# One stage for constants, modulation head, norm, features and the q, k, v projection

## The chip, the cores and the metric

The program runs on one core of one Trainium2 chip. A core has TensorE (PE, matmuls and transposes), VectorE (DVE), ScalarE (ACT), GpSimd (POOL) and SyncE (SP, which here issues nearly all DMAs), an on-chip memory SBUF of 128 partitions, and PSUM, into which TensorE writes. The metric is the device time of one execution in microseconds (us); smaller is better.

## The reference

A transformer block of depth 2 on x of 1 x 1024 tokens x 1024 features, in float32. What matters here is the head of the first layer:

```python
cs = jax.nn.silu(c)
mod = cs @ ada_w[l] + ada_b[l]
sh1, sc1, gt1, sh2, sc2, gt2 = [m[:, None, :] for m in jnp.split(mod, 6, -1)]
h = rmsnorm(x, norm_g[l, 0]) * (1.0 + sc1) + sh1
z = h @ mix_in
qb, kb, vb = (t.reshape(B_, S_, N_HEADS_B, HEAD_DIM) for t in jnp.split(z[..., IN_COLS_A:], 3, -1))
qb = rope(qb, pos)
kb = rope(kb, pos)
```

The modulation `mod` has 6 x 1024 numbers for each layer; the first layer's features need the first two sixths, shift and scale. Then follow recurrent and windowed mixers, a gated convolution layer, a Fourier layer and a second gated layer.

## The kernel before

The kernel is a sequence of stages. Each is one block with a program for each engine, and at a block's end all engines meet in a barrier (`Scope.block`). Engines order themselves within a block by semaphores. Every engine executes its own instructions in order, and so does each DMA queue's issuer.

The stages that the change touches are the first five. `make_constants` writes the identity and a head mask. `load_columns` loads 16 small tables row-wise, has TensorE turn them, and DVE copies them into columns. `modulation_head` computes the first four of 24 chunks (512 columns each) of the modulation: SP loads each chunk as two halves of 1 MB; DVE runs, for every chunk, a chain of eight instructions that add one of eight blocks of rows of `ada_w` times silu(c) (line 140; two chunks are interleaved); TensorE adds over the partitions with a column of ones; ACT copies the row and stores it to DRAM. `norm_to_features` loads x (8 tiles of 128 tokens), squares and sums it on ACT, loads shift and scale back as columns, scales x on DVE by the reciprocal root (POOL computes that with a power), has TensorE transpose it (line 301), and makes the features: DVE applies gain and shift (`h32`), ACT rounds to the high part `h_hi`, and POOL and DVE subtract to get the low part `h_lo`.

`project_qkv` multiplies the features with three blocks of weights (q, k, v). Each product is three matmuls (`split_products`, high by high, high by low, low by high). The weights come in 24 tiles through a ring of four (`w_raw`); ACT rounds each to `w_hi`, POOL makes `w_lo` (line 430), and tile n is loaded only when low part n-4 is done. For each block and each of eight token tiles there is one group of 24 matmuls (8 blocks of features), groups being numbered n = 0 to 23. Group n uses PSUM bank n mod 4. After a group of q or k, DVE applies the rotary tables (lines 457 to 464, "rope"), TensorE turns the result (line 478), and ACT stores it.

In the same stage twelve more chunks of the modulation stream through two slots (`ModulationStream`). On SP, chunks 0 to 3 stand behind weight tile 15, and the others behind weight tile 23. Chunk c from the third on is loaded when the chain of chunk c-2 has ended. DVE runs chunk c's chain (line 179) behind rope 2c+1, and TensorE adds it up (line 187) behind group 2c+3. So DVE's order is rope 0, rope 1, chunk 0, rope 2, rope 3, chunk 1 and so on; TensorE's is group 0, group 1, turn 0, group 2, turn 1, group 3, turn 2, sum of chunk 0, group 4.

The two lines that order the sums and chains:

```python
            return 3 + 2 * c if c < 7 else 17 + 3 * (c - 7) // 2
                        if summed_at(c) - 2 == n:
```

## Time and profile before

| | before |
|---|---|
| time, median of 3 runs | 2945.14 us |
| runs | 2944.81, 2945.14, 3172.86 us |
| the profiled execution's own time | 2942.27 us |
| its span, first to last instruction | 2940.4 us |
| TensorE busy | 2632.1 us (90%) |
| DVE, ACT, POOL busy | 1587.1, 1127.0, 943.1 us |
| DMA, mean over the span | 118 GB/s |

The profile is that of one execution. Times are in us from the span's start. A timeline gives, for merged runs of like instructions, start, length, engine, line, operation, what it writes and reads, count, and in brackets the idle time before it with what ended it. "SPq" is a DMA's issue on SP. A busy TensorE is not one at its peak; PEclk is the clock granted to it, 1.00 being 2.4 GHz and 0.50 being 1.2 GHz.

### The profile page before, as it was taken

What the parts mean: (1) busy time and instruction counts of PE and PEld (TensorE: products, weight loads), DVE (VectorE), ACT (ScalarE), POOL (GpSimd) and SP (SyncE); (2) the same over time, 40 slices, a digit from 0 to 9 for tenths busy, and PEclk for the clock granted to TensorE, in tenths of its full rate; (3) what the DMA queues carried; (4) which work ended last, traced back from release to release, by engine and by line L of the source; (5) the groups of instructions that cost most, each with busy time, mean ns of one, the idle gap of its engine ahead of it and who ended that gap; (6) DMA issues with size and microseconds to landing.
All of it is one profiled execution on the core that took longest, in us unless ns stands there. A gap on an engine that the chain in (4) does not pass through costs nothing. (4 is left out here: it accounts for less than half of the span.)

```text
span 2940.4 us, 54937 instructions
## 1 busy us (share of the span) xinstructions
PE 2632.1 (90%) x23160; PEld 2148.2 (73%) x23160; DVE 1587.1 (54%) x2286; ACT 1127.0 (38%) x1791; POOL 943.1 (32%) x645
## 2 busy tenths in 40 slices
PE   2688999796899999996999999999797999999998
PEld 0466755464889888775888888877575888888887
DVE  4565642255565454564655556445745655556445
ACT  1311243353333333343444444445343444444434
POOL 0510212101112111212777772000232677774000
PEclk7899999898999999998999999999798999999999
DMA  5556634602311211322222226643132222225654
GB/s 174 183 198 221 209 129 179 215 21 62 89 46 53 83 46 68 109 73 72 74 85 79 86 86 220 193 157 126 67 108 86 65 86 86 76 82 186 204 186 148
DMA packets 299010, 346.50 MB, mean 118 GB/s; under 512 B 31485, under 2 KB 227290, under 8 KB 298766
## 3 DMA queue, kind: packets, MB, share of 16 engines
q1 hardware_dynamic: 289118, 336.65, 35.3%
q10 hardware_dynamic: 9648, 6.34, 0.7%
q8 instruction: 185, 3.03, 0.4%
q14 instruction: 59, 0.48, 0.0%
HBM read 271.59 MB, written 71.35 MB: 117 GB/s over the span
## 5 line engine op out<-in xcount | busy, mean ns | idle before, releaser
L2835 POOL TENSOR_TENSOR cg_u_lo<-cg_u_raw,cg_u_hi 128x512 fp32r<-128x512 f32 x216 | 328.0, 1526 | 139.2 <-ACT cg_u_hi L2721 139.2
L307 PE MATMUL cg_ps<-m_hi,cg_u_hi 128*128 128x512 f32 x844 | 331.7, 393 | 32.7 <-POOL cg_u_lo L2835 28.4
L309 PE MATMUL cg_ps<-m_hi,cg_u_lo 128*128 128x512 f32 x844 | 330.4, 392 | 0.0
L308 PE MATMUL cg_ps<-m_lo,cg_u_hi 128*128 128x512 f32 x808 | 316.1, 391 | 0.0
L2721 ACT ACTIVATE cg_u_hi<-cg_u_raw 128x512 fp32r<-128x512 f32 x216 | 132.2, 629 | 387.4 <-PE cg_ps L309 235.1
L307 PEld LDWEIGHTS cg_ps<-m_hi,cg_u_hi 128*128 128x128 f32 x844 | 159.9, 189 | 68.0 <-POOL cg_u_lo L2835 29.2
L2885 DVE SCALAR_TENSOR_TENSOR cg_z<-cg_ps,top_conv_f,cg_z 128x1023 f32<-128x1023 f32 x88 | 112.9, 1283 | 137.1 <-ACT cg_z L2745 137.1
L307 PE MATMUL cg_ps<-over_y_tx,cg_u_hi 128*128 128x512 f32 x480 | 186.8, 389 | 0.0
L308 PE MATMUL cg_ps<-over_y_tx,cg_u_hi 128*128 128x512 f32 x480 | 186.8, 389 | 0.0
L309 PE MATMUL cg_ps<-over_y_tx,cg_u_lo 128*128 128x512 f32 x480 | 186.8, 389 | 0.0
L309 PEld LDWEIGHTS cg_ps<-m_hi,cg_u_lo 128*128 128x128 f32 x844 | 159.8, 189 | 33.5
L308 PEld LDWEIGHTS cg_ps<-m_lo,cg_u_hi 128*128 128x128 f32 x808 | 152.9, 189 | 31.7
L2835 POOL TENSOR_TENSOR cg_u_lo<-cg_u_s,cg_u_hi 128x512 fp32r<-128x512 f32 x80 | 103.6, 1295 | 63.6 <-ACT cg_u_hi L2721 63.6
L1752 POOL TENSOR_TENSOR rw_kd<-rw_kd,rw_kx 128x512 f32<-128x512 f32 x16 | 23.6, 1472 | 304.2 <-ACT rw_kd L1700 304.2
L2888 DVE SCALAR_TENSOR_TENSOR cg_z<-cg_ps,top_conv_f,cg_z 128x1023 f32<-128x1023 f32 x88 | 112.9, 1283 | 3.1
L307 PE MATMUL za_ps<-h_hi,za_w_hi 128*128 128x512 f32 x256 | 103.6, 405 | 11.1 <-POOL za_w_lo L1053 11.1
L2745 ACT ACTIVATE cg_z<-cg_ps,top_conv_f 128x1024 f32<-128x1024 f32 x88 | 98.1, 1115 | 20.9 <-DVE cg_ps L2942 11.6
L309 PEld LDWEIGHTS cg_ps<-over_y_tx,cg_u_lo 128*128 128x128 f32 x480 | 90.1, 188 | 18.7
L307 PEld LDWEIGHTS cg_ps<-over_y_tx,cg_u_hi 128*128 128x128 f32 x480 | 90.1, 188 | 18.7
L308 PEld LDWEIGHTS cg_ps<-over_y_tx,cg_u_hi 128*128 128x128 f32 x480 | 90.1, 188 | 18.7
L307 PE MATMUL cg_ps<-over_f_d_hi,cg_a_hi 128*128 128x512 f32 x248 | 97.4, 393 | 6.4 <-DVE cg_a_lo L2904 6.4
L309 PE MATMUL za_ps<-h_hi,za_w_lo 128*128 128x512 f32 x256 | 100.7, 393 | 0.0
(468 smaller groups left out, 6492.2 us busy)
## 6 DMA issues: line engine op xcount, KB each, us to landing
cg_u_raw<-in_ffn_up SPq DMA_DIRECT2D x88, 512.0 KB, 5.4
cg_u_raw<-in_ffn_down SPq DMA_DIRECT2D x64, 512.0 KB
qkv_mw<-in_ada_w SPq DMA_DIRECT2D x12, 2048.0 KB
over_f_d_raw<-in_ffn_down SPq DMA_DIRECT2D x48, 512.0 KB
scr_act<-cg_z SPq DMA_DIRECT2D x44, 512.0 KB, 2.7
mod_w<-in_ada_w SPq DMA_DIRECT2D x8, 1024.0 KB
za_w_raw<-in_mix_in SPq DMA_DIRECT2D x16, 512.0 KB, 4.9
za_out<-in_ada_w SPq DMA_DIRECT2D x8, 1024.0 KB
```

Source lines behind the costliest of these rows:

```text
L307: nc.tensor.matmul(out, a_hi, b_hi, start=first, stop=False)
L308: nc.tensor.matmul(out, a_hi, b_lo, start=False, stop=False)
L309: return nc.tensor.matmul(out, a_lo, b_hi, start=False, stop=last)
L1752: TT_(kd[g][:, :, :], kd[g][:, :, :], kx[g][:, :, :], ALU.mult).then_inc(f_kd[g], 1)
L2721: A(u_hi[:, n % RING], source(g, i), ACT.Copy).then_inc(uhi_done, 1)
L2745: A(z[:, x, :], both(g, x), ACT.Copy, scale=conv_cols[:, 1, g + x * FT:g + x * FT + 1]).then_inc(mid_done, 1)
L2835: G.tensor_tensor(u_lo[:, n % RING], source(g, i), u_hi[:, n % RING].bitcast(F32), ALU.subtract).then_inc(ulo_done, 1)
L2885: V.scalar_tensor_tensor(z[:, x, 1:S], both(g, x)[:, 0:S - 1], conv_cols[:, 0, c:c + 1], z[:, x, 1:S], ALU.mult, ALU.add).then_inc(left_do ...
L2888: V.scalar_tensor_tensor(z[:, x, 0:S - 1], both(g, x)[:, 1:S], conv_cols[:, 2, c:c + 1], z[:, x, 0:S - 1], ALU.mult, ALU.add).then_inc(con ...
```

## The change

The five stages become one block, `features_and_qkv`. The kernel keeps all of x on chip (`x`, and transposed `xt`), in the place that `h_hi` and `h_lo` take later.

SP loads c, six tiles of x, the columns (19 now: two parts of the modulation's bias and the norm's weights are new among them), two more tiles of x, and then the four head chunks as halves through the stream's two slots; a half of chunk 2 or 3 waits until the same half of the chunk two before it has been read. Behind them come the weights, and the rotary tables behind the fourth weight tile.

ACT squares x tile by tile, takes the root itself (`Sqrt`; POOL's power is gone), and copies the transposed tile out of PSUM one tile later. DVE inverts the root and scales x, tile by tile, all eight ahead of the first head chunk. The chains of the head chunks are one after the other, the first link without the bias. TensorE sums a chunk straight into columns in PSUM (four matmuls), DVE adds the bias there, and no row goes to DRAM for them.

The features are made a block of 1024 tokens at a time: DVE makes `h32` from `xt`, ACT makes `h_hi` from `xt` as well, and DVE makes all of `h_lo`. TensorE multiplies the first four token tiles of q with the feature blocks as they come: for each of the first six blocks all four tiles, and then for each tile the last two blocks. The four groups keep their numbers 0 to 3. The turns and the chunk sum that stood between them now come behind all four. From group 4 on the loop is as before.

```diff
-def modulation_head(nc, c, ada_w, ada_b, mod_d, consts):
...
-def norm_to_features(nc, name, x_src, norm_row, mod_row, at, consts, h_hi, h_lo):
...
-def project_qkv(nc, mix_in, h_hi, h_lo, consts, rope_cos, rope_sin, qk_d, v_d, ada_w, ada_b, mod_d):
+def features_and_qkv(nc, x_src, cond, mix_in, columns, x, xt, h_hi, h_lo, consts, rope_cos, rope_sin, qk_d, v_d, ada_w, ada_b, mod_d):
...
+        HEAD_ORDER = [("x", t) for t in range(TT)] + [("w", j, half) for j in range(HEAD) for half in range(2)]
...
                 if c < 2:
                     sp.wait_ge(ms.pad_clear, 1)
+                    sp.wait_ge(row_done, HEAD * KT)
...
-            sp.dma_start(cos[:, :, :], rope_cos.rearrange("(t p) e -> p t e", p=P)).then_inc(tab_loaded, 16)
-            sp.dma_start(sin[:, :, :], rope_sin.rearrange("(t p) e -> p t e", p=P)).then_inc(tab_loaded, 16)
+            def head_chunk(j, half):
+                k = slice(half * KH, (half + 1) * KH)
+                if j >= 2:
+                    sp.wait_ge(row_done, (j - 2) * KT + (half + 1) * KH)
+                sp.dma_start(ms.w[:, j % 2, k], ada_w[0].rearrange("(t p) (e n) -> e p t n", p=P, n=CHUNK)[j][:, k]).then_inc(head_loaded[j][half], 16)
+
+            sp.dma_start(ccol[:, :], cond.rearrange("o (t p) -> p (o t)", p=P), allow_slow_non_contiguous=True).then_inc(c_loaded, 16)
+            for n, (kind, *at) in enumerate(HEAD_ORDER):
+                if kind == "w":
+                    head_chunk(*at)
+                else:
+                    sp.dma_start(x[:, at[0], :], x_src[at[0] * P:(at[0] + 1) * P, :]).then_inc(x_loaded[at[0]], 16)
+                if n == 5:
+                    for i, (src, _) in enumerate(columns):
+                        sp.dma_start(rows[0:sizes[i], i, :], src).then_inc(cols_loaded[i], 16)
             for n in range(NC * KT):
                 cb, k = divmod(n, KT)
                 if n >= R:
                     sp.wait_ge(lo_done, n - R + 1)
                 sp.dma_start(w_raw[:, n % R, :], w_v[k, :, 4 * WA + cb * WA:4 * WA + (cb + 1) * WA]).then_inc(raw_loaded[n % R], 16)
+                if n == R - 1:
+                    sp.dma_start(cos[:, :, :], rope_cos.rearrange("(t p) e -> p t e", p=P)).then_inc(tab_loaded, 16)
+                    sp.dma_start(sin[:, :, :], rope_sin.rearrange("(t p) e -> p t e", p=P)).then_inc(tab_loaded, 16)
...
+            def square(t):
+                act.wait_ge(x_loaded[t], 16)
+                if t:
+                    act.wait_ge(ss_done, t)
+                A(sq[:, :], x[:, t, :], ACT.Square, accum_out=ss[:, t:t + 1]).then_inc(ss_done, 1)
+                act.wait_ge(ss_done, t + 1)
+                A(root[:, t:t + 1], ss[:, t:t + 1], ACT.Sqrt, scale=1.0 / D, bias=eps[:, :]).then_inc(root_done, 1)
+
+            def evict(t):
+                act.wait_ge(xs_turned, t + 1)
+                A(xt[:, :, t * P:(t + 1) * P], x_bank(t), ACT.Copy).then_inc(xt_done, 1)
+
+            def feature_high(f):
+                act.wait_ge(gain_done, 1)
+                act.wait_ge(shift_done, 1)
+                A(h_hi[:, f, :], xt[:, f, :], ACT.Identity, scale=gain[:, f:f + 1], bias=shift[:, f:f + 1]).then_inc(fhi_done, 1)
...
-            split(0)
+            act.wait_ge(c_loaded, 16)
+            A(sig[:, :], ccol[:, :], ACT.Sigmoid).then_inc(sig_done, 1)
+            act.wait_ge(eps_set, 1)
+            for t in range(TT):
+                square(t)
+                if t:
+                    evict(t - 1)
+            evict(TT - 1)
+            for k in range(R):
+                weight_high(0, k)
+            act.wait_ge(xt_done, TT)
+            for f in range(KT):
+                feature_high(f)
+                if f + R < KT:
+                    weight_high(0, f + R)
             split(1)
...
+            nc.gpsimd.memset(ident[:, :], 0.0).then_inc(zeroed, 1)
+            nc.gpsimd.memset(eps[:, :], RMS_EPS).then_inc(eps_set, 1)
+            pool.wait_ge(zeroed, 1)
+            nc.gpsimd.affine_select(out=ident[:, :], in_=ident[:, :], compare_op=ALU.not_equal, fill=1.0, base=0,
+                                    pattern=[[-1, P]], channel_multiplier=1).then_inc(ident_set, 1)
+            for n in range(NC * KT):
+                cb, k = divmod(n, KT)
+                pool.wait_ge(hi_done, n + 1)
+                nc.gpsimd.tensor_tensor(w_lo[:, cb % 2, k, :], w_raw[:, n % R, :], w_hi[:, cb % 2, k, :].bitcast(F32),
+                                        ALU.subtract).then_inc(lo_done, 1)
...
+            def head_rows(j, half):
+                dve.wait_ge(head_loaded[j][half], 16)
+                acc = ms.acc[:, j % 2, :]
+                for k in range(half * KH, (half + 1) * KH):
+                    w = ms.w[:, j % 2, k, :]
+                    if k:
+                        dve.wait_ge(row_done, j * KT + k)
+                        V.scalar_tensor_tensor(acc, w, silu[:, k:k + 1], acc, ALU.mult, ALU.add).then_inc(row_done, 1)
+                    else:
+                        if j >= 2:
+                            dve.wait_ge(chunk_summed, j - 1)
+                        V.tensor_scalar(acc, w, silu[:, 0:1], None, ALU.mult).then_inc(row_done, 1)
+            def scale_x(t):
+                dve.wait_ge(root_done, t + 1)
+                V.reciprocal(rstd[:, t:t + 1], root[:, t:t + 1]).then_inc(rstd_done, 1)
+                dve.wait_ge(rstd_done, t + 1)
+                V.tensor_scalar(x[:, t, :], x[:, t, :], rstd[:, t:t + 1], None, ALU.mult).then_inc(xs_done, 1)
+            def copy_columns():
+                dve.wait_ge(cols_turned, len(columns))
+                for i, (_, dst) in enumerate(columns):
+                    V.tensor_copy(dst, pt[:, 0, starts[i]:starts[i] + sizes[i]]).then_inc(cols_copied, 1)
+            def feature_low(f):
+                dve.wait_ge(h32_done, f + 1)
+                dve.wait_ge(fhi_done, f + 1)
+                V.tensor_tensor(h_lo[:, f, :], h32[:, f % 4, :], h_hi[:, f, :].bitcast(F32), ALU.subtract).then_inc(flo_done, 1)
...
+                else:
+                    dve.wait_ge(chunk_summed, HEAD)
...
+            for n, (kind, *at) in enumerate(HEAD_ORDER):
+                if kind == "w":
+                    head_rows(*at)
+                else:
+                    scale_x(*at)
+                if n == 11:
+                    copy_columns()
+            dve.wait_ge(chunk_summed, HEAD)
+            dve.wait_ge(cols_copied, len(columns))
+            V.tensor_tensor(shift[:, :], mps[:, 0, 0:KT], shift_b[:, :], ALU.add).then_inc(shift_done, 1)
+            V.tensor_tensor(scale[:, :], mps[:, 0, KT:2 * KT], scale_b[:, :], ALU.add).then_inc(scale_done, 1)
+            dve.wait_ge(scale_done, 1)
+            V.scalar_tensor_tensor(gain[:, :], scale[:, :], 1.0, g[:, :], ALU.add, ALU.mult).then_inc(gain_done, 1)
+            dve.wait_ge(gain_done, 1)
+            dve.wait_ge(xt_done, TT)
+            for f in range(KT):
+                if f >= 4:
+                    dve.wait_ge(flo_done, f - 3)
+                V.tensor_scalar(h32[:, f % 4, :], xt[:, f, :], gain[:, f:f + 1], shift[:, f:f + 1], ALU.mult, ALU.add).then_inc(h32_done, 1)
+                if f:
+                    feature_low(f - 1)
+            feature_low(KT - 1)
             dve.wait_ge(tab_loaded, 32)
+            dve.wait_ge(flo_done, KT)
...
+            def turn_x(t):
+                pe.wait_ge(ident_set, 1)
+                pe.wait_ge(xs_done, t + 1)
+                if t >= 2:
+                    pe.wait_ge(xt_done, t - 1)
+                for f in range(KT):
+                    ins = nc.tensor.transpose(x_bank(t)[:, f, :], x[:, t, f * P:(f + 1) * P], ident[:, :])
+                ins.then_inc(xs_turned, 1)
+            def sum_chunk(j):
+                pe.wait_ge(ones_set, 1)
+                pe.wait_ge(row_done, (j + 1) * KT)
+                for i in range(CHUNK // P):
+                    at = j * (CHUNK // P) + i
+                    ins = nc.tensor.matmul(mps[:, 0, at:at + 1], ms.acc[:, j % 2, i * P:(i + 1) * P], ones[:, :], start=True, stop=True)
+                ins.then_inc(chunk_summed, 1)
...
+            def product(cb, t, k):
+                n = cb * TT + t
+                return split_products(nc, ps[:, n % 4, :], h_hi[:, k, t * P:(t + 1) * P], h_lo[:, k, t * P:(t + 1) * P],
+                                      w_hi[:, cb % 2, k, :], w_lo[:, cb % 2, k, :], k == 0, k == KT - 1)
+            for n, (kind, *at) in enumerate(HEAD_ORDER):
+                if kind == "x":
+                    turn_x(*at)
+                elif at[1]:
+                    sum_chunk(at[0])
+                if n == 9:
+                    turn_columns()
+            for k in range(KT - 2):
+                pe.wait_ge(flo_done, k + 1)
+                pe.wait_ge(lo_done, k + 1)
+                for t in range(4):
+                    product(0, t, k)
+            for t in range(4):
+                for k in (KT - 2, KT - 1):
+                    pe.wait_ge(flo_done, k + 1)
+                    pe.wait_ge(lo_done, k + 1)
+                    ins = product(0, t, k)
+                ins.then_inc(mm_done, 1)
             for cb in range(NC):
...
-                    for k in range(KT):
-                        ins = split_products(nc, ps[:, n % 4, :], h_hi[:, k, t * P:(t + 1) * P], h_lo[:, k, t * P:(t + 1) * P],
-                                             w_hi[:, cb % 2, k, :], w_lo[:, cb % 2, k, :], k == 0, k == KT - 1)
-                    ins.then_inc(mm_done, 1)
+                        for k in range(KT):
+                            ins = product(cb, t, k)
...
-def load_columns(nc, groups, consts):
...
-def make_constants(nc, consts):
...
-        load_columns(nc, groups, consts)
-        modulation_head(nc, a["c"], a["ada_w"], a["ada_b"], scr["mod"], consts)
+        for v, n in ((a["ada_b"][0, 0:D], "shift_b"), (a["ada_b"][0, D:2 * D], "scale_b"), (a["norm_g"][0, 0], "norm_g")):
+            groups.append((v.rearrange("(m p) -> m p", p=P), consts[n][:, :]))
...
+                o = Scope(nc, octx, "over_h0")
+                x, xt = o.sb("x", [P, TT, D]), o.sb("xt", [P, KT, S])
...
-            norm_to_features(nc, "n0", x0, a["norm_g"][0, 0], scr["mod"][0], 0, consts, h_hi, h_lo)
-            project_qkv(nc, a["mix_in"], h_hi, h_lo, consts, tab["rope_cos"], tab["rope_sin"], scr["qk"], scr["v"],
-                        a["ada_w"], a["ada_b"], scr["mod"])
+            features_and_qkv(nc, x0, a["c"], a["mix_in"], groups, x, xt, h_hi, h_lo, consts, tab["rope_cos"],
+                             tab["rope_sin"], scr["qk"], scr["v"], a["ada_w"], a["ada_b"], scr["mod"])
...
```

## Rows read from the trace of the kernel before

**Rows 1.** The page's first line.
```profile
span 2940.4 us, 54937 instructions
```
**Rows 2.** Stretches: length, busy PE PEld DVE ACT POOL, PEclk, DMA share, GB/s.
```profile
0.00:11.50 11.50, 4.30 (x16) 2.85 (x16) 1.87 (x19) 0.00 (x0) 0.70 (x6) 1.00 0.06 16
11.50:49.50 38.00, 6.99 (x8) 0.66 (x8) 23.58 (x35) 3.84 (x6) 0.00 (x0) 0.91 0.62 222
49.50:67.00 17.50, 0.00 (x0) 0.00 (x0) 0.42 (x3) 9.19 (x16) 1.75 (x2) 0.53 0.73 241
67.00:91.00 24.00, 11.21 (x64) 8.94 (x64) 20.51 (x28) 10.10 (x16) 16.58 (x12) 0.78 0.00 0
91.00:108.50 17.50, 0.00 (x0) 0.00 (x0) 0.91 (x1) 5.67 (x9) 9.93 (x9) 0.50 0.68 182
```
**Rows 3.** Timeline of PE: products 1 and 25, first turn, group 4.
```profile
108.54 0.79 PE L307 MATMUL qkv_ps<-qkv_w_hi,h_hi 128*128 128x512 f32 x1 [24.06 <-POOL qkv_w_lo L430]
...
115.69 0.39 PE L307 MATMUL qkv_ps<-qkv_w_hi,h_hi 128*128 128x512 f32 x1
...
121.14 0.60 PE L478 MATMUL qkv_pt<-top_ident,qkv_rot 128*128 128x128 f32 x4
...
134.47 0.50 PE L307 MATMUL qkv_ps<-qkv_w_hi,h_hi 128*128 128x512 f32 x1
```
**Rows 4.** Timeline: first constants, the issues of x, the first square.
```profile
0.73 0.20 POOL L547 MEMSET top_ident<- 128x128 f32 x1 [0.29 <-POOLq L3562]
...
50.08 3.83 SPq L232 DMA_DIRECT2D n_x<-in_x  x8
...
53.80 1.06 ACT L243 ACTIVATE n_sq<-n_x 128x1024 f32<-128x1024 f32 x1 [5.78 <-DMA n_x<-in_x]
```
**Rows 5.** A later norm's timeline; groups by line (busy, mean ns): scaling, table loads.
```profile
1339.45 1.06 ACT L1974 ACTIVATE early_yb<-early_w 128x1024 f32<-128x1024 f32 x1 [3.63 <-DVE early_w L2045]
...
1340.64 0.29 ACT L1976 ACTIVATE mo_t_ms<-mo_t_ss,mo_t_eps 128x1 f32<-128x1 f32 x1
1340.96 0.16 DVE L2017 RECIPROCAL mo_t_rstd<-mo_t_ms 128x1 f32<-128x1 f32 x1 [1.59 <-ACT mo_t_ms L1976]
...
1354.52 1.97 PE L2056 MATMUL mo_pt<-top_ident,early_yb 128*128 128x128 f32 x8 [10.94 <-ACT early_yb L1982]
...
L280 DVE TENSOR_SCALAR n_x<-n_x,n_rstd 128x1024 f32<-128x1024 f32 x8 | 5.4, 746 | 1.8 <-POOL n_rstd L253 1.8
...
L1968 ACT ACT_TABLE_LOAD x2 | 2.6, 1283 | 0.0
```
**Rows 6.** Timeline of DVE: the chain of stream chunk 0.
```profile
123.41 0.74 DVE L179 SCALAR_TENSOR_TENSOR qkv_macc<-qkv_mw,top_silu,qkv_mb 128x512 f32<-128x512 f32 x1
124.18 5.48 DVE L179 SCALAR_TENSOR_TENSOR qkv_macc<-qkv_mw,top_silu,qkv_macc 128x512 f32<-128x512 f32 x7
```
**Rows 7.** Groups by line: a subtraction of 1024 columns on DVE, weight lows on POOL.
```profile
L2902 DVE TENSOR_TENSOR over_f_d_lo<-cg_u_raw,over_f_d_hi 128x1024 fp32r<-128x1024 f32 x38 | 46.5, 1225 | 75.6 <-ACT over_f_d_hi L2759 75.6
...
L430 POOL TENSOR_TENSOR qkv_w_lo<-qkv_w_raw,qkv_w_hi 128x512 fp32r<-128x512 f32 x24 | 31.0, 1321 | 58.7 <-ACT qkv_w_hi L383 58.4
```
**Rows 8.** Timeline of a later stage: POOL and DVE side by side.
```profile
1348.11 2.34 POOL L2039 TENSOR_TENSOR m_lo<-m_f,m_hi 128x1024 fp32r<-128x1024 f32 x1 [9.82 <-ACT m_hi L1986]
1348.17 3.36 DVE L2045 TENSOR_TENSOR early_w<-early_w,early_bon 128x1024 f32<-128x1024 f32 x1
```
**Rows 9.** Timelines of SP, DVE and PE around chunk 4 of the stream.
```profile
175.03 0.43 SPq L169 DMA_DIRECT2D qkv_mw<-in_ada_w  x1
...
185.13 0.75 DVE L179 SCALAR_TENSOR_TENSOR qkv_macc<-qkv_mw,top_silu,qkv_mb 128x512 f32<-128x512 f32 x1 [9.96 <-DMA qkv_mb<-in_ada_b]
...
191.54 0.69 DVE L457 TENSOR_TENSOR qkv_rc<-qkv_ps,qkv_cos 128x512 f32<-128x512 f32 x1
...
193.73 1.11 PE L478 MATMUL qkv_pt<-top_ident,qkv_rot 128*128 128x128 f32 x4 [8.67 <-DVE qkv_rot L464]
...
197.47 0.40 PE L309 MATMUL qkv_ps<-qkv_w_hi,h_lo 128*128 128x512 f32 x1
```

277 lines of the change are left out of this document (57 added, 220 removed).

## The prediction

> **What bounds the kernel now.** I read the page's span first [rows 1], then the busy time by stage for the first 110 us [rows 2], then the timeline of each of those stages. The rest of the kernel is TensorE's: from the first q, k, v product on, matmuls follow each other, and every stage ends in a barrier of all engines. Whatever makes the first products start earlier therefore shortens the end by the same amount, as long as the work behind them keeps its order.
>
> Ahead of the first product [rows 2] show stages that don't overlap. Constants and columns (0 to 11.5 us) load hardly anything. The modulation head (to 49.5) moves 222 GB/s while DVE is busy 23.6 of 38 us; ACT and POOL do next to nothing, and x is not touched. The norm's first part (to 67) moves x at 241 GB/s with DVE idle. The features (to 91) move nothing at all. Then the weights of q are fetched, with TensorE's granted clock at 0.50, its 1.2 GHz level [rows 2], and the first product starts at 108.54, after 24 us of waiting for a weight's low part [rows 3]. The first 24 products take 7.15 us, the next 24 take 5.45 (0.227 each), so the start at the low level costs 1.7 us. Group n=4 of the products starts at 134.47 [rows 3]. I compare before and after at this point, since from there both kernels run the same loop with the same queues.
>
> **The change, part by part.** Four stages and their barriers become one, and what remains is a chain that I follow in absolute time.
>
> *x and its norm.* The first block's engines start at 0.73 [rows 4]; SP has only the conditioning vector ahead of x, so x's first issue is at about 1.2. From issue to the first square took 3.72 (50.08 to 53.80) [rows 4]: x tile 0 is there at 4.9. SP then issues 19 column loads ahead of the last two x tiles. At x's own 0.48 an issue (3.83 for eight [rows 4]) they cost at most 9.1 us of SP's queue; the last tile is then issued by 14 and there by 20, and ACT wants it at about 25. They cost nothing while ACT is slower than that, and up to 3 us if it is not.
>
> On ACT a tile costs square plus square root, 1.48 us from start to end (1339.45 to 1340.93), then a copy out of PSUM, at the square's 1.06 [rows 5]. From the root, the reciprocal and the scaling on DVE (0.2 plus 0.75) and eight transposes (1.97 in a burst after idle time) lead to that copy: 3.05 us with the hand-overs [rows 5]. ACT executes square t, root t, copy t-1 in order. Two tiles so take 3.05 + 2.5 = 5.5, or 2.75 a tile. Tile 0's root ends at 4.9 + 1.48 + 1.28 for one table load = 7.7, tile 1's at 9.3, tile 2's at 13.3 (the first copy waits for its transposes), tile 7's at 13.3 + 5 x 2.7 = 26.8. Scaled: 27.8. With transposes twice as fast ACT alone would set 2.5 a tile: 1.8 us less. I take the slow value, since here too TensorE comes from idle time.
>
> The square root needs its table. [rows 5] have only two loads, of 1.28, at the line of the roots, which serves four residuals of eight tiles with squares between, so square and root share a table; I count one load here. One more comes in the next stage ahead of its first tanh: 0 to 1.3, and I take 0, as ACT waits there for TensorE's products. The Trainium skill, ScalarE: Activation LUTs, "What ACT_TABLE_LOAD costs", gives 2.66 us for a switch with its drain; by that the sum would be 1.4 us longer. The rows show only the 1.28.
>
> *Head rows.* They stand behind the eighth scaling in DVE's queue. A link of the chain costs 0.783 (seven in 5.48 [rows 6]), and the first is now a product by a scalar at half the scaling's width, about 0.4: 5.9 a chunk, 23.6 for four. DVE's 23.6 us in the old head [rows 2] say that the rows themselves get no faster; they only stop waiting in a stage of their own. Between them are 19 column copies, 3.0 us at the reciprocal's 0.16 [rows 5]; they overlap, I take 1.7. The first two chunks have landed in time: 222 GB/s at a DMA share of 0.62 [rows 2] is 358 when busy, so x and chunk 0 (6.3 MB) are there at 22, chunk 1 at 28, wanted at 34. The third and fourth chunk's halves are asked for as soon as a half is read, 10 us ahead. With four of POOL's weight lows alongside (0.5) the rows end at 53.6.
>
> *Gain.* The old way was store, barrier, load: x's issue at 50.08 [rows 4], no features until 67 [rows 2]. Now four matmuls into columns (half a burst of transposes is the nearest: 0.6 to 1.0, and a hand-over) and three tiny DVE instructions (0.16 to 0.2 each) give 1.9: 55.5.
>
> *Features and first products.* DVE makes two h32 tiles and the first low part, 0.75 + 0.75 + 1.22 [rows 5, 7], with hand-overs; the first product starts at 58.4. Weights are there: their loads are issued at about 40, behind the last head chunk. From here TensorE takes 2.7 us for the 12 products of a feature tile, DVE 1.97, so TensorE sets the pace. 96 products at 0.227 are 21.8, with the start at the low level 1.7: end at 81.9.
>
> POOL's weight lows now run beside DVE's features. [rows 8] show such a pair: POOL 2.34, and the DVE sum beside it 3.36, where a plain one of that size costs 1.22 [rows 7]. So a low of 1.32 can hold DVE for its whole time. Eight of them fall into the features. Only what makes the last two features later than TensorE wants them counts: 0 to 3 us. I take 1.5: 83.4.
>
> *The new stall.* All four first groups now end together, in the last 4.1 us. DVE's order is rope 0, rope 1, modulation chunk 0, rope 2, and TensorE needs rope 2 ahead of group 4. Chunk 0 has to be there. SP issues it behind weight tile 15, which waits for weight low 12, and ACT comes to those tiles only after the eight feature highs (8 x 1.1 and four casts from 55.5, then four lows at 1.32 [rows 7]): issue at 73.4, or 76.4 with POOL held up; I take 75. A chunk was usable 10.1 us after its issue (175.03 to 185.13) [rows 9]; at 85.1, then, against 83.6 when DVE comes free. Its rows take 6.25 [rows 6], rope 2 takes 2.1 (191.54 to the turn at 193.73) [rows 9]: 93.5. TensorE has idled over 8 us. After the like stall of before (8.67) it needed from 193.73 to 197.02 (two products ahead of 197.47) for one turn, two sums and the slow first products [rows 9]. So 3.4 more: group 4 at full pace at 96.9.
>
> **Sum.** 134.5 - 96.9 = 37.6 us. The profiled span of 2940.4 becomes 2902.8, its own run 2942.3 becomes 2904.7. The median of the runs is 2945.1, 2.9 over that run; against it I predict 2907.5.
>
> **Rivals.**
> - *POOL waits for DVE.* In [rows 8] the later of the two waits a whole instruction. If each of the eight lows waits one DVE subtraction (1.22), the last comes 9.8 later than 73.4, chunk 0 is usable at 93, group 4 runs at 105: 29 us won, 2916. For it: [rows 8]. Against: there POOL came first and DVE paid, who has slack here. The Trainium skill, SBUF — State Buffer, "Who interferes with whom", says that whichever issues first gets the shared pair of ports for the whole instruction and the other blocks fully; the trace agrees, with 3.36 for 1.22.
> - *TensorE stays slow.* If DVE falls behind in the features, TensorE gets gaps and may stay at 1.2 GHz: 96 products at twice 0.227 are 43.6 us, end at 102, group 4 at 114: 20 us won, 2925. For it: 3.36 + 0.75 a feature is more than 2.7. Against: POOL has about one low for every two DVE instructions.
> - *The later stall goes too.* The 8.67 us [rows 9] wait for chunk 4. If the other start brings that chunk ahead, 46 us are won: 2899. Against: the chunk stands behind weight tile 23, which waits for group 8, as before.
> - *Chunk 0 comes so late that all is lost.* Its place is SP's queue behind weight tile 15. Each us that it is usable after 85.1 costs one, and the kernel is slower than before once that is past 122.7, when each of the eight lows takes 4.7 us longer than in the sum; at 6.6 it gives 2960. Against: the worst pair [rows 8] adds 2.1, and that for a low of twice the size.
>
> **Chances.** The forecast (30 to 45 us won) 0.72; POOL waits 0.14; TensorE slow 0.07; later stall gone 0.05; slower 0.02. The likeliest gives 2907.5. Its own unknowns (transposes 1.8, tables 2.7, pairs 0 to 3, chunk 0's issue 3, x up to 3) make some 7 us either way; the range reaches to the first rival and towards the third: 2895 to 2921. The 2% that a measurement of this kernel can tell from no change are 59 us. No case reaches that alone: without the new stall 49 us would be won, without the later one 46: faster by more 0.03, within 0.96, slower 0.01.
>
> **What would show it.** Right: the eighth scaling near 28, the first product near 58, TensorE idle some 8 us ahead of group 4 with DVE's rope as the releaser, group 4 near 97, and unchanged lengths of all later stages. A table load at every square, more than 3 us a tile on ACT, or head rows that wait for their loads would break the first steps; a first product past 65 breaks the sum. POOL lows of over 2 us with chunk 0 past 90 mean the first rival; a granted clock at half through all of the first 96 products means the second. A later stage that grows by what was won would break the claim that the first product sets the end.

## The result, and the profile after

The changed kernel took 2924.74 us (median of four runs, 2921.21 to 2928.92) against 2946.61 for the kernel before, a ratio of 0.9926 with a 95% interval of 0.9908 to 0.9943. That is 21.9 us won where 37.6 were predicted, and the time lies 3.7 us above the range. By two per cent it is no change, as said. One run of before, 3172.86 us, was disturbed; the 2946.61 still counts it, and without it the median of before is 2945.14 and 20.4 us are won.

The profiled execution has a span of 2923.6 us, 16.8 less than before [rows 1]. Its stretches (length, busy PE PEld DVE ACT POOL, PEclk, DMA share, GB/s), against [rows 2]:

```profile
5.00:28.00 23.00, 12.47 (x56) 10.41 (x57) 7.42 (x17) 18.86 (x32) 0.00 (x0) 0.78 0.94 344
28.00:57.00 29.00, 8.86 (x51) 8.38 (x51) 27.73 (x51) 3.54 (x5) 6.37 (x4) 0.54 0.77 235
57.00:62.00 5.00, 1.84 (x8) 1.78 (x8) 2.91 (x7) 2.36 (x3) 0.53 (x1) 0.50 0.02 5
62.00:91.00 29.00, 25.65 (x97) 19.73 (x98) 27.64 (x22) 13.50 (x18) 22.64 (x12) 0.90 0.64 208
91.00:103.00 12.00, 4.20 (x16) 1.82 (x15) 11.39 (x19) 1.79 (x3) 0.00 (x0) 0.67 0.57 189
```

The stages of before now overlap: x is loaded and normed until 28, the head's rows run until 57, features and first products until 91, and then a stretch follows in which TensorE is busy for 4.20 of 12 us. The timelines show the points that the prediction named (start, length, engine, line; in brackets the idle time before and what ended it): the first square and the eighth scaling; the last two head chunks and POOL's weight lows beside the second; gain; first product; features with and without a low beside them; chunk 0's load, its rows, the turn that waits; and the next stage, which began at 275.83 before.

```profile
5.45 1.06 ACT L264 ACTIVATE over_rope_sq<-over_h_x 128x1024 f32<-128x1024 f32 x1 [2.03 <-DMA over_h_x<-in_x]
...
27.16 0.76 DVE L364 TENSOR_SCALAR over_h_x<-over_h_x,qkv_rstd 128x1024 f32<-128x1024 f32 x1
...
41.91 5.54 DVE L354 SCALAR_TENSOR_TENSOR qkv_macc<-qkv_mw,top_silu,qkv_macc 128x512 f32<-128x512 f32 x7
47.37 1.50 DVE L358 TENSOR_SCALAR qkv_macc<-qkv_mw,top_silu 128x512 f32<-128x512 f32 x1
48.91 8.19 DVE L354 SCALAR_TENSOR_TENSOR qkv_macc<-qkv_mw,top_silu,qkv_macc 128x512 f32<-128x512 f32 x7
...
46.96 6.37 POOL L340 TENSOR_TENSOR qkv_w_lo<-qkv_w_raw,qkv_w_hi 128x512 fp32r<-128x512 f32 x4 [45.49 <-ACT qkv_w_hi L252]
...
59.39 0.17 DVE L406 SCALAR_TENSOR_TENSOR qkv_gain<-qkv_scale,top_norm_g 128x8 f32<-128x8 f32 x1
...
62.31 0.80 PE L131 MATMUL qkv_ps<-qkv_w_hi,h_hi 128*128 128x512 f32 x1 [3.23 <-DVE h_lo L374]
...
66.09 1.77 DVE L412 TENSOR_SCALAR over_rope_h<-over_h_xt,qkv_gain,qkv_shift 128x1024 f32<-128x1024 f32 x1
67.78 2.31 DVE L374 TENSOR_TENSOR h_lo<-over_rope_h,h_hi 128x1024 fp32r<-128x1024 f32 x1
70.02 0.80 DVE L412 TENSOR_SCALAR over_rope_h<-over_h_xt,qkv_gain,qkv_shift 128x1024 f32<-128x1024 f32 x1
70.74 1.21 DVE L374 TENSOR_TENSOR h_lo<-over_rope_h,h_hi 128x1024 fp32r<-128x1024 f32 x1
...
61.48 7.54 POOL L340 TENSOR_TENSOR qkv_w_lo<-qkv_w_raw,qkv_w_hi 128x512 fp32r<-128x512 f32 x4 [8.14 <-ACT qkv_w_hi L252]
71.48 15.63 POOL L340 TENSOR_TENSOR qkv_w_lo<-qkv_w_raw,qkv_w_hi 128x512 fp32r<-128x512 f32 x8 [2.47 <-ACT qkv_w_hi L252]
...
79.21 0.38 SPq L96 DMA_DIRECT2D qkv_mw<-in_ada_w  x1
...
91.25 0.74 DVE L106 SCALAR_TENSOR_TENSOR qkv_macc<-qkv_mw,top_silu,qkv_mb 128x512 f32<-128x512 f32 x1
...
99.84 1.12 PE L473 MATMUL qkv_pt<-top_ident,qkv_rot 128*128 128x128 f32 x4 [7.80 <-DVE qkv_rot L435]
100.89 1.86 PE L114 MATMUL qkv_mps<-qkv_macc,top_ones 128*1 128x512 f32 x2
...
245.77 1.00 SPq L613 DMA_DIRECT2D za_w_raw<-in_mix_in  x2
```

Two losses stand against the forecast. The first lies here: beside POOL's lows each DVE instruction takes about 1 us more (1.77 for 0.80, 2.31 for 1.21), and the first four groups end at 90.9 in place of 83.4. The second lies in stages that nobody touched. The next stage begins 30.06 us earlier (275.83 - 245.77), but the end comes only 16.8 earlier: from there on the kernel before takes 2664.6 us (2940.4 - 275.83) and the changed one 2677.8. The first three stages behind q, k, v and the first gated layer, in the kernel before and then in the changed one (same columns):

```profile
275.80:563.60 287.80, 253.70 (x960) 170.97 (x960) 121.41 (x111) 85.71 (x86) 57.95 (x25) 0.95 0.51 179
563.60:713.10 149.50, 136.34 (x2176) 94.55 (x2176) 75.75 (x224) 76.52 (x165) 8.19 (x4) 0.96 0.27 72
713.10:1205.90 492.80, 429.81 (x12032) 414.62 (x12032) 265.77 (x488) 177.77 (x384) 96.20 (x74) 0.93 0.23 64
...
1363.80:2072.90 709.10, 679.21 (x2992) 560.58 (x2992) 386.10 (x446) 311.62 (x456) 319.95 (x229) 0.98 0.37 121
```

```profile
245.70:537.90 292.20, 258.40 (x960) 174.30 (x960) 121.34 (x111) 88.27 (x88) 58.46 (x25) 0.93 0.51 176
537.90:693.60 155.70, 142.99 (x2176) 99.31 (x2176) 75.72 (x224) 76.30 (x165) 8.24 (x4) 0.91 0.24 70
693.60:1186.50 492.90, 430.99 (x12032) 416.44 (x12032) 263.65 (x488) 177.81 (x384) 96.16 (x75) 0.92 0.23 64
...
1343.70:2055.60 711.90, 681.97 (x2992) 562.62 (x2992) 386.23 (x446) 311.72 (x456) 320.94 (x229) 0.97 0.38 120
```

In the first two the counts of TensorE's instructions are the same and DVE's time is the same within 0.1, but TensorE's busy time grows by 4.7 and 6.7 us, and its granted clock falls from 0.95 and 0.96 to 0.93 and 0.91. The same instructions run for longer at the 1.2 GHz level: behind q, k, v the granted clock stands at 0.50 for 224.0 us in the kernel before and for 268.0 in the changed one. Only ACT has more to do there, two table loads in the next stage (88 instructions for 86); they are not the cause, since rope, below, has them too and takes 287.3 us for that stage. Of the 13.2 us, the first two stages hold 10.6; 2.8 more lie behind the recurrence, in the first gated layer (711.9 against 709.1).

### The profile page after: what moved, and what is told of

Read it like the earlier page. It is cut to its first block and busy times, and to the rows that moved or that the text cites. A ratio compares the mean times of both kernels' runs of the same rounds, so it can differ in the third digit from the quotient of the medians.

```text
span 2923.6 us, 54896 instructions
## 1 busy us (share of the span) xinstructions
PE 2653.4 (91%) x23187; PEld 2169.9 (74%) x23187; DVE 1601.9 (55%) x2293; ACT 1136.1 (39%) x1798; POOL 935.1 (32%) x632
## 5 line engine op out<-in xcount | busy, mean ns | idle before, releaser
L131 PE MATMUL cg_ps<-m_hi,cg_u_hi 128*128 128x512 f32 x844 | 332.0, 393 | 32.7 <-POOL cg_u_lo L2794 28.4
L2704 ACT ACTIVATE cg_z<-cg_ps,top_conv_f 128x1024 f32<-128x1024 f32 x88 | 98.1, 1115 | 20.9 <-DVE cg_ps L2901 11.6
L132 PE MATMUL za_ps<-h_lo,za_w_hi 128*128 128x512 f32 x256 | 102.4, 400 | 0.0
```

Source lines behind the costliest of these rows:

```text
L131: nc.tensor.matmul(out, a_hi, b_hi, start=first, stop=False)
L132: nc.tensor.matmul(out, a_hi, b_lo, start=False, stop=False)
L2704: A(z[:, x, :], both(g, x), ACT.Copy, scale=conv_cols[:, 1, g + x * FT:g + x * FT + 1]).then_inc(mid_done, 1)
```

## The experiments

Unless it says otherwise, an edit is made to the changed kernel. "Rest" is the time from the next stage's first row to the end, in the profiled execution. In brackets stands the part of a time in which TensorE's granted clock was 0.50, added up from the trace. Each kernel has one trace, and not all were run side by side; the ratios are to runs of before beside them.

| kernel | median us | ratio to before, 95% interval | next stage begins | that stage (at 0.50) | rest (at 0.50) |
|---|---|---|---|---|---|
| before | 2946.61 | 1 | 275.8 | 287.8 (28.4) | 2664.6 (224.0) |
| changed | 2924.74 | 0.9926, 0.9908 to 0.9943 | 245.8 | 292.2 (39.6) | 2677.8 (268.0) |
| after_again | 2923.85 | 0.9922, 0.9905 to 0.9940 | 245.5 | 292.3 (39.7) | 2674.9 (258.3) |
| late3 | 2922.70 | 0.9922, 0.9908 to 0.9937 | 250.2 | 289.8 (33.2) | 2672.1 (248.0) |
| hold1 | 2916.38 | 0.9898, 0.9883 to 0.9913 | 248.7 | 292.0 (39.5) | 2666.9 (240.0) |
| hold2 | 2917.95 | 0.9909, 0.9892 to 0.9925 | 249.5 | 290.4 (34.4) | 2665.2 (238.3) |
| before_late | 2944.94 | 1.0002, 0.9993 to 1.0012 | 276.8 | 287.2 (26.9) | 2665.6 (231.0) |
| hold_before | 2949.85 | 1.0007, 0.9997 to 1.0018 | 278.4 | 291.7 (39.1) | 2667.0 (243.5) |
| nolow | 2912.41 | 0.9888, 0.9869 to 0.9908 | 238.4 | 292.4 (39.8) | 2668.3 (248.2) |
| rope | 2901.52 | 0.9847, 0.9832 to 0.9862 | 230.2 | 287.3 (26.3) | 2662.9 (231.0) |
| rope_dvelow | 2914.25 | 0.9894, 0.9878 to 0.9911 | 241.3 | 291.3 (38.7) | 2673.8 (247.0) |
| rope_inter | 2893.70 | 0.9824, 0.9808 to 0.9839 | 223.7 | 287.3 (27.9) | 2669.8 (239.5) |
| best | 2905.76 | 0.9871, 0.9852 to 0.9890 | 232.3 | 291.5 (38.9) | 2670.9 (244.0) |
| best2 | 2891.96 | 0.9818, 0.9802 to 0.9835 | 217.3 | 291.7 (39.2) | 2667.8 (237.5) |

**nolow: what POOL's lows cost DVE.**

```diff
+            nc.gpsimd.memset(w_lo[:, 0, :, :].bitcast(F32), 0.0).then_inc(low_clear, 1)
+            pool.wait_ge(low_clear, 1)
             for n in range(NC * KT):
                 pool.wait_ge(hi_done, n + 1)
+                if n < KT:
+                    pool.sem_inc(lo_done, 1)
+                    continue
```

> The changed kernel without POOL's weight lows of q: their tiles are set to zero during x, and the counter goes on when the high part is there (the low parts of q's weights are left out of the products). Theory (POOL and DVE share their way to memory, so that each low holds DVE up for about 1.1 us): the fourth head chunk's seven links take 5.5 in place of 8.2, the first product starts near 58.5 in place of 62.3, every DVE instruction of the features takes 0.80 or 1.21, and the first four groups end near 82 to 84 in place of 90.9; DVE is no longer what TensorE waits for there. Rival (DVE is late by its own count of instructions and hand-overs): the first product starts past 61, and the groups end past 89.

DVE's fourth chunk, gain, first product, POOL's first lows of all, DVE's last low parts beside them, and the first turns of the finished groups:

```profile
47.12 0.48 DVE L364 TENSOR_SCALAR qkv_macc<-qkv_mw,top_silu 128x512 f32<-128x512 f32 x1
47.64 5.54 DVE L360 SCALAR_TENSOR_TENSOR qkv_macc<-qkv_mw,top_silu,qkv_macc 128x512 f32<-128x512 f32 x7
...
55.48 0.17 DVE L412 SCALAR_TENSOR_TENSOR qkv_gain<-qkv_scale,top_norm_g 128x8 f32<-128x8 f32 x1
...
58.41 0.80 PE L131 MATMUL qkv_ps<-qkv_w_hi,h_hi 128*128 128x512 f32 x1 [3.24 <-DVE h_lo L380]
...
67.58 12.44 POOL L346 TENSOR_TENSOR qkv_w_lo<-qkv_w_raw,qkv_w_hi 128x512 fp32r<-128x512 f32 x8 [62.66 <-ACT qkv_w_hi L253]
...
69.34 4.54 DVE L380 TENSOR_TENSOR h_lo<-over_rope_h,h_hi 128x1024 fp32r<-128x1024 f32 x2
...
83.02 1.14 PE L479 MATMUL qkv_pt<-top_ident,qkv_rot 128*128 128x128 f32 x8
...
93.27 1.12 PE L479 MATMUL qkv_pt<-top_ident,qkv_rot 128*128 128x128 f32 x4 [9.11 <-DVE qkv_rot L441]
94.32 1.86 PE L114 MATMUL qkv_mps<-qkv_macc,top_ones 128*1 128x512 f32 x2
```

The theory holds, and the rival (DVE late by its own work) falls. With POOL quiet until 67.58 the stage runs near to the prediction's sum: gain at 55.65 (55.5 predicted), first product at 58.41 (58.4), groups at 83.0 (83.4). Group 4 starts at 96.11 at the low level, which is worth a start at 97.3 at full pace (96.9). That it comes so near is in part luck: the sum had 2.0 us for lows that cost nothing here, and gain takes 0.6 and the 96 products 1.1 longer than in the sum. One expectation missed: the last three DVE instructions of the features are slow here too (1.86, and 4.54 for two), beside POOL's lows of the second block, but TensorE does not wait for them. In the changed kernel it waited for DVE's low parts four times (6.3 us in all) and never for a weight, so the loads that also come earlier here are not what won. The next stage begins 7.3 us earlier than in the changed kernel, though DVE's links and features are the same instructions. The wait ahead of the turn grows to 9.11, since the groups end before DVE has done chunk 0; 1.22 of it is chunk 0's load.

**rope: the new stall and the old one.**

```diff
-            return 3 + 2 * c if c < 7 else 17 + 3 * (c - 7) // 2
+            return (5, 7, 9, 11, 13, 15, 16, 17, 18, 20, 21, 23)[c]
```

> The changed kernel, with the modulation chunks 0 to 6 summed two product groups later (5, 7, 9, 11, 13, 15, 16 for 3, 5, 7, 9, 11, 13, 15), so that DVE does ropes 2 and 3 ahead of chunk 0's rows. Theory (chunk 0 stands ahead of rope 2): TensorE's wait of 7.80 us ahead of group 4 goes and group 4 begins near 95 in place of 102.7; chunk 4 is wanted two groups (11 us) later, so that its stall of 8.7 us goes too, and the next stage begins near 230 in place of 245.8. Rival (the wait only moves): rope 4 comes late behind chunk 0 in the same way, TensorE idles 5 us or more ahead of the fifth group's turn, and the next stage begins past 240. What the later stages make of the earlier start is not forecast to better than 10 us.

The first three turns, the turn that waits later, and the next stage's first row; then, apart, that later turn in the changed kernel:

```profile
91.38 1.03 PE L473 MATMUL qkv_pt<-top_ident,qkv_rot 128*128 128x128 f32 x8
93.08 0.66 PE L473 MATMUL qkv_pt<-top_ident,qkv_rot 128*128 128x128 f32 x4 [0.67 <-DVE qkv_rot L435]
...
146.50 1.12 PE L473 MATMUL qkv_pt<-top_ident,qkv_rot 128*128 128x128 f32 x4 [2.44 <-DVE qkv_rot L435]
...
230.20 1.00 SPq L613 DMA_DIRECT2D za_w_raw<-in_mix_in  x2
```

```profile
163.13 1.12 PE L473 MATMUL qkv_pt<-top_ident,qkv_rot 128*128 128x128 f32 x4 [8.69 <-DVE qkv_rot L435]
```

The wait ahead of group 4 is all but gone (7.80 has become 0.67), and the later one has become 2.44: of the 16.5 us in two waits for a rope in the changed kernel 3.1 are left. The next stage begins 15.6 us earlier, as expected (near 230), and the kernel is 23 us faster than the changed one by the medians. What goes beyond the 15.6 lies, by the profiles, in the later stages (2662.9 us for 2677.8, with 231.0 at the low level for 268.0), and the edit was not made for that. The rival fell: rope 4 behind chunk 0 is not late, since two whole groups of products cover it.

**late3, before_late, after_again: the later stages.** late3 holds SP's first load back behind three memsets, before_late does so in the head of before with a shorter one, after_again is the changed kernel itself.

```diff
+            for i in range(3):
+                V.memset(rc[:, :, :], 0.0).then_inc(late, 1)
+                dve.wait_ge(late, i + 1)
...
+            sp.wait_ge(late, 3)
             sp.dma_start(ccol[:, :], ...
```

> The changed kernel, with its first loads held back behind three memsets of 128 x 1024 (about 3 us in all); nothing else differs. Theory A (where the later stages fall to the 1.2 GHz clock depends on the instant at which they begin): the time from the first row of the next stage to the end, 2677.8 us in the changed kernel and 2664.6 before, comes out otherwise by 3 us or more, either way, and the rows of granted clock 0.50 behind that point lie elsewhere in the work. Rival B (the changed kernel costs its later stages some 13 us by itself, by memory or by addresses): it stays at 2677.8 within 1.5, and the span is 2923.6 + 3 = 2926.6. Rival C (chance from execution to execution): spans of equal kernels differ by as much as 13 us.

> The kernel before, with the head's first load held back behind one memset of 128 x 512 (about 0.6 us). Theory A (the instant at which the later stages begin decides where they fall to 1.2 GHz): the time from the first row of the stage behind q, k, v to the end, 2664.6 us, changes by 3 us or more. Rival B (it is the changed kernel's own doing): 2664.6 within 1.5, and the time grows by 0.6 or by nothing.

> The changed kernel once more, for its later stages and for its spread. In the first six traces the time from the next stage's first row to the end was 2664.5 and 2665.5 (before and before_late), 2662.8 (rope), 2668.3 (nolow), 2672.1 (late3) and 2677.7 (the changed kernel), for the same instructions. Theory A (it depends on the instant at which the later stages begin against the instants at which the granted clock changes, and that differs from execution to execution): this trace gives another value than 2677.7 by 3 us or more, with the first stage at 245.5 again, and the median of more runs comes down from 2924.7 towards 2917 to 2921. Rival B (something of the changed kernel lengthens its later stages by about 10 us): 2674 to 2682 again, and a median of 2923 to 2927.

late3 began its next stage 4.4 us later and was no slower: the rest took 2672.1, 5.7 less than 2677.8, with the same work. So rival B's 2677.8 within 1.5 fails. before_late changed nothing (2665.6), where theory A asked for 3 us. after_again came out as rival B had it: 2674.9 is 2.9 less than 2677.8, just under the 3 that theory A asked for, and its median did not come down (2923.85). Rival C, chance, can't be put aside for single traces: the ten runs of the changed kernel lie between 2914.36 and 2929.02 us, at mean granted clocks from 0.947 (the two fastest) to 0.941, and 45 runs of the kernel before between 2940.06 and 2952.93. So each theory has a miss. By the medians the changed kernel loses 8 to 10 of its 30 us in the later stages both times, and yet not by the work that it does, since rope, with the same new code, shows 2662.9 us there.

**hold1, hold2, hold_before: the same work, begun a little later.**

```diff
...
+            hold(nc, (512,))      # hold2: (1024,)
             project_and_prepare(nc, a["mix_in"], ...
```

`hold` is an empty stage: one memset on DVE and the closing barrier.

> The changed kernel, with an empty stage between q, k, v and the next one (one memset of 128 x 512 on DVE and the barrier that closes a stage, about 1.5 us); all work is the same. In ten traces the next stage, with the same instructions each time, took 287.2 to 287.8 us (before, before_late, rope, rope_inter) or 291.3 to 292.4 (the changed kernel twice, nolow, rope_dvelow, best), late3 289.8; in the long ones the granted clock stood at 0.50 near 170, 194 and 211 us behind the stage's first row, in the short ones for 6.8 us near 206 or less. Theory A (only the instant at which the stage begins against the instants of change decides): this stage comes out at 287 to 290 in place of 292.2, and the stages behind q, k, v at 2663 to 2672 in place of 2677.7 and 2674.9, so that the whole is no slower than the changed kernel in spite of the wait. Rival B (the changed kernel's own memory traffic or addresses lengthen it): 292 again, 2675 to 2678 behind it, and the whole 1.5 us longer.

> As hold1, with a memset of 128 x 1024, about 0.5 us more. Theory A: again another length of the next stage than 292.2, between 287 and 290, and 2663 to 2672 behind q, k, v. Rival B: 292 and 2675 to 2678, the whole 2 us longer than the changed kernel.

> The kernel before, with the same empty stage ahead of the stage behind q, k, v as hold1; all work is the same. hold1 began its next stage 3.1 us later than the changed kernel and was 7 us faster. Theory A (the instant decides, and the changed kernel had an unlucky one, the kernel before a lucky one at 2664.5): here the stages behind it take 2664 to 2675, no less than before, and the whole is 3 to 10 us longer than the kernel before. Rival D (an empty stage ahead of the next one helps by itself, whatever the instant, as by settled transfers): the whole is shorter here too, by 3 us or more, near 2941.

The stages behind it in hold1 (columns as above):

```profile
248.70:540.70 292.00, 258.61 (x960) 174.37 (x960) 121.42 (x111) 88.28 (x88) 58.01 (x25) 0.93 0.51 176
540.70:691.60 150.90, 137.51 (x2176) 96.13 (x2176) 75.76 (x224) 76.50 (x165) 8.19 (x4) 0.94 0.25 72
691.60:1181.60 490.00, 428.23 (x12032) 413.53 (x12032) 263.68 (x488) 177.69 (x384) 96.18 (x74) 0.93 0.23 65
```

One and the same step of the attention stage in the changed kernel, and then in hold1:

```profile
567.81 1.97 PE L1208 MATMUL att_t<-top_ident,att_pr 128*128 128x128 f32 x8
569.71 1.23 PE L1194 MATMUL att_s<-att_k,att_qp 64*128 64x256 f32 x4
```

```profile
571.07 1.09 PE L1221 MATMUL att_t<-top_ident,att_pr 128*128 128x128 f32 x8
572.09 0.70 PE L1207 MATMUL att_s<-att_k,att_qp 64*128 64x256 f32 x4
```

The next stage begins 2.9 us later than in the changed kernel, and the kernel ends 8 us sooner: the rest takes 2666.9 in place of 2677.8, in hold2 2665.2. Against the kernel before of the same runs the two win 30.6 and 29.0 us by the medians, the changed kernel, which was not run beside them, 20.4 to 21.9 and 20.9. The intervals of the ratios overlap (0.9883 to 0.9913 and 0.9892 to 0.9925 against 0.9908 to 0.9943), so the size of what came back is not settled. All eight runs of the two took at most 2919.16 us, eight of the ten of the changed kernel more. The expectation missed the place: the first of the later stages stayed at 292.0 in hold1. What came back came in the attention stage (150.9 for 155.7; its transposes take 1.09 in place of 1.97), in the recurrence (490.0 for 492.9) and behind it. In hold_before the same empty stage gave nothing: the rest took 2667.0, 2.4 more than before, and the median is 2.3 above that of before. So it does not help by itself where nothing was lost; the 3 to 10 us that theory A asked for did not come either.

What the length of the next stage goes with can be read. It has 26.3 to 28.4 us at 0.50 in the four traces of 287.2 to 287.8 us, 33.2 and 34.4 in late3 and hold2, and 38.7 to 39.8 in the eight of over 291. The first rise of the granted clock to 1.00 behind the stage's first row comes after 10.22 to 12.05 us in the six shorter ones, and after 12.14 to 13.51 in the eight long ones. The stretch from 11.9 to 13.0 us behind that row, in the changed kernel and in rope, both with TensorE busy throughout (columns as above):

```profile
257.67:258.77 1.10, 1.10 (x4) 0.81 (x4) 0.86 (x2) 0.00 (x0) 0.00 (x0) 0.50 1.05 388
```

```profile
242.10:243.20 1.10, 1.10 (x7) 0.89 (x6) 1.06 (x2) 0.00 (x0) 0.00 (x0) 1.00 1.05 387
```

So in this stage theory A, that the place of the clock's changes against the stage's start decides, agrees with all fourteen traces, if by little at the edge (12.05 against 12.14). It is an agreement read afterwards, and for this stage alone.

**rope_dvelow, rope_inter, best, best2: towards a faster kernel.** rope_dvelow is rope with q's eight weight lows on DVE, each behind a feature low. rope_inter is rope with half chunks of the head between pairs of x tiles. best is both, and best2 is best with ACT's order changed.

```diff
 # rope_dvelow: DVE, in the features
                     feature_low(f - 1)
+                    weight_low(f - 1)
...
 # rope_inter
+        for q in range(4):
+            HEAD_ORDER += [("x", 2 * q), ("x", 2 * q + 1), ("w", q // 2, q % 2)]
...
 # best2: ACT, in the features
-                if f + R < KT:
-                    weight_high(0, f + R)
+                if R - 1 <= f < KT - 1:
+                    weight_high(0, f + 1)
```

> The kernel rope, with the eight weight lows of q on DVE, one behind each feature low, in place of POOL. Theory (a low costs DVE more while POOL does it than when DVE does it itself): by half of the feature low's 1.21 a weight low of half its size takes 0.6 on DVE; the head rows run at 5.54 for seven links throughout, the first product starts near 59, a feature takes 0.8 + 1.2 + 0.6 = 2.6 on DVE, below TensorE's 2.7, so that the first four groups end near 84 in place of 89.8 and the next stage begins near 224 in place of 230.0. Rival (the ring of four weight tiles becomes the limit, low to load to high to low): TensorE waits for weight lows 4 to 7 and the groups end past 88.

> The kernel rope, with the head's half chunks between pairs of x tiles (x0, x1, half, x2, x3, half and so on) in SP's and DVE's order, and the columns loaded behind the fourth half. Theory (DVE idles two thirds of the x phase, and TensorE, ACT and the loads leave room): rows end near 45 in place of 55.9, bounded by 12.6 MB at 358 GB/s = 35 us from 4 on and the last half's rows behind it; gain near 48, and the next stage begins near 220 in place of 230.0. Rival (a half chunk of 3 us on DVE holds up scaling, transposes and ACT's copies, so that the x phase grows by what it takes in): the eighth scaling comes past 36, rows end past 51, and the next stage begins past 225.

> rope, with both: the weight lows of q on DVE and the half chunks between pairs of x tiles. Theory: the gains add up, about 6 and 10 us, and the next stage begins near 214; with 2663 to 2672 for the later stages the whole comes to 2879 to 2889. Rival: with the rows ended sooner the weights' loads and highs come too late for the first features, and one of the two gains is lost: next stage past 220.

> The kernel best, with ACT's highs of weight tiles 4 to 7 each moved two places back, behind feature highs 3 to 6 (before: behind feature highs 0 to 3). Theory (in rope_dvelow and best each feature high stood in ACT's queue behind a weight high that waited for its load, 6.4 us a feature in place of 2.6, and that load waited for the low that DVE had just done): the features take 2.6 each, the first four groups end near 76 and the next stage begins near 215, against 223.5 in rope_inter and 232.0 in best; with 2663 to 2674 behind it the whole comes to 2880 to 2891. Rival (tile 4's load itself is too late): TensorE waits over 5 us for weight lows, and the next stage begins past 220.

rope_dvelow's next stage begins 11 us later than rope's, where it was to begin 6 earlier. A weight low takes 0.68 on DVE and the head's rows run at full pace, as expected, but ACT shows a ring:

```profile
62.78 0.63 ACT L252 ACTIVATE qkv_w_hi<-qkv_w_raw 128x512 fp32r<-128x512 f32 x1 [5.71 <-DMA qkv_w_raw<-in_mix_in]
63.32 1.23 ACT L275 ACTIVATE h_hi<-over_h_xt,qkv_shift,qkv_gain 128x1024 fp32r<-128x1024 f32 x1
69.14 0.63 ACT L252 ACTIVATE qkv_w_hi<-qkv_w_raw 128x512 fp32r<-128x512 f32 x1 [4.60 <-DMA qkv_w_raw<-in_mix_in]
```

ACT executes in order, and each feature high stands behind a weight high that waits for a load, which waits for the low that DVE has just done: 6.4 us a feature. That is the rival's loop, with ACT's order as its last link. best has the same loop (232.3 in place of 214). best2 takes ACT out of it: ACT's first four feature highs run together, the first product starts at 50.71, TensorE waits for a weight low just once (3.9), and the next stage begins at 217.3 (215 expected). rope_inter began it at 223.7 (220 expected): its eighth scaling comes at 28.61, 2.65 later than in rope (25.96) and 1.45 later than in the changed kernel; but its fourth head chunk lies beside POOL's lows, so that rows end at 49.4, not 45.

best2 is the fastest kernel here, 2891.96 us, 55 less than before and 33 less than the changed kernel in its own, other runs. From rope_inter, 2893.70 in other runs, it cannot be told apart.

## Why the prediction was wrong, and where it was right

Two steps failed: the price of POOL's lows beside DVE, and the later stages' lengths, which were to stay as they were. The overlap itself and the new stall came as said.

*x and its norm* held: one added table load of 1.28, the eighth scaling done at 27.92 (27.8 predicted).

*Head rows* held for three chunks (0.48 and 5.54 each). The fourth, beside POOL's four lows, took 1.50 and 8.19: rows end at 57.1 in place of 53.6. The prediction gave these lows 0.5; nolow shows 3.7 (9.7 for 6.0).

*Gain* took 2.5 in place of 1.9, in nolow too, for TensorE's sums at the 1.2 GHz level (1.84, and DVE waits 2.02).

*Features and first products*: here the first step failed. "Only what makes the last two features later than TensorE wants them counts: 0 to 3 us. I take 1.5." Against nolow it was 4.0 in this part (28.6 us from the first product to the end of the groups, for 24.6) and 3.7 in the rows, and 7.3 of both is left at the next stage, where the sum had 2.0. Two things were wrong. Twelve lows fell into the features (7.54 for four, 15.63 for eight), not eight, since POOL goes on with the second block's. And the slack was taken as enough: DVE needs 1.97 a feature alone, TensorE 2.7. Beside lows a feature takes 3.93 (66.09 to 70.02), two lows 3.8 to 3.9: each of DVE's two instructions then waits about 1 us for one low, less than the low's own 1.32. The price per pair was not far from [rows 8] (there 2.14 for a low of twice the size, here 1.0 to 1.1); what was missing was the count, about one low for each instruction of DVE while POOL had lows, which the prediction denied ("about one low for every two DVE instructions"). The Trainium skill, SBUF — State Buffer, "Who interferes with whom", has the rule that whichever of the two issues first holds the shared pair and the other blocks; the trace agrees in kind, as the two alternate, and shows that one held instruction costs the other about 1 us here.

*The new stall* held: over 8 us predicted, 7.80 measured and 9.11 without the lows, with rope 2 behind chunk 0 on DVE as its cause (rope). The load of chunk 0 was issued at 79.21 rather than 75 (75.50 in nolow), but its rows began without a wait for it. Group 4 started at 102.68 at the low level, worth 104.0 at full pace: 7.1 us after the 96.9, and 6.7 after the 97.3 of nolow (of the sum's 3.4 behind the stall its own rows give 3.3).

*"Unchanged lengths of all later stages"* is the second step that failed, and the larger one: 13.2 us in the profiles, 8 to 10 by the medians (30.1 less 20.4 to 21.9). The one change that it counted there, a table load at 0 to 1.3 us, came as two loads and cost nothing that shows (rope has both). The prediction named what would show it ("a later stage that grows by what was won would break the claim that the first product sets the end"), but gave it no rival and no price; its one price of the kind is 1.7 us for a start at the low level [rows 3]. Shown is that the growth is TensorE's granted clock in untouched work: 44.0 us more at 0.50, and over the fourteen traces a longer rest goes with more time there, though not to the us. In single traces delays of 2.9 to 4.4 us, with the same work, took 5.7 to 12.6 us of it away. Not shown is what sets the level: the next stage took 287.2 to 287.8 in four traces and 289.8 to 292.4 in ten, and no edit accounts for that split (before short and hold_before long, rope short and best2 long). That the instant at which a stage begins decides agrees with the clock's first rise in the next stage; for the stages behind it it is argued from the delays, not shown: the changed kernel's medians were alike in two sets of runs, and an empty stage between the stages also adds a barrier, which hold_before excludes for the kernel before alone.

Of the rivals, "POOL waits for DVE" came near in size (29 us won against 30.06 at the next stage), which is luck, since it was the other engine that paid: POOL's lows took 1.95, and DVE was the one that TensorE waited for. "TensorE stays slow" did not come, with 0.90 granted in the features. "The later stall goes too" did not come by itself (8.7 us at the same place), but rope took it away.

The sum at the end: 37.6 predicted; 7.5 less came at the next stage (the lows cost 7.3 for the 2.0 in the sum, other terms 2.2 more than in it), which leaves 30.1; 13.2 lost behind it leaves 16.8 in the profiles; by the medians 20.4 to 21.9.

## What to carry to other kernels

When work of POOL is put beside a chain on DVE, count one wait for each pair of instructions that can alternate, over all that POOL has queued, and compare DVE's stretched pace, not its own, with the engine behind it. Look for what a chain in one engine's queue stands ahead of: moving the modulation chunks two groups back changed one line and brought the next stage 15.6 us forward, half of what the whole change did. And a gain of ten or twenty microseconds at the start needs a look at the granted clock of the untouched stages behind it, since here they took 8 to 13 of 30 us back.

## What the runs showed of the hardware

A product by a scalar with one tile as input was slowed as much as a subtraction of two: 0.48 became 1.50 and 0.80 became 1.77 beside POOL's subtraction, 1.21 became 2.31. POOL's own took 1.59 beside the head's rows and 1.89 to 1.95 beside the features, against 1.32 before [rows 7]. The Trainium skill, SBUF — State Buffer, "Who interferes with whom", says that such a product can enter a mode that uses the shared pair; these rows agree.

The same stages, instruction for instruction on TensorE, took 2662.9 to 2677.8 us over fourteen traces, with 224.0 to 268.0 us of it at the 1.2 GHz level, and a kernel whose later stages began 2.9 us later ended 8 us sooner in its trace.
